# Norms of the memory branch and of the gating branch, rearranged in an encoder layer on eight cores

**Trace summary.** How to read it: one execution, slowest core, us unless ns; L and a number is a source line. 1 busy time by engine, 2 the same in 40 slices (tenths; PEclk the granted TensorE clock), 3 DMA queues, 4 the chain that set the end, 5 groups by cost and what they waited for, 6 DMA issues and landing times.

```text
span 2489.3 us, 35797 instructions; the slowest of 8 cores (2472.3 to 2489.3 us)
## 1 busy us (share of the span) xinstructions
PE 2395.5 (96%) x14700; PEld 1217.2 (49%) x14700; DVE 708.0 (28%) x1148; ACT 897.5 (36%) x1045; POOL 51.9 (2%) x101
## 2 busy tenths in 40 slices
PE   5999989999999979899999999999999999999998
PEld 2444446777777634344444444444444444444443
DVE  2666672111100343422222223422212212211221
ACT  3666548999999645111111112110011001001100
POOL 1000000000000000000000000000000000000000
PEclk8999999999999988799999999999999999999999
DMA  9999414001020211445434556434544453345442
GB/s 191 178 187 183 99 27 95 27 28 35 10 35 2 68 34 34 81 70 88 69 68 83 86 118 137 84 68 81 85 73 68 81 89 68 68 81 88 69 102 102
DMA packets 27568, 201.53 MB, mean 81 GB/s; under 512 B 2960, under 2 KB 3216, under 8 KB 15120
## 3 DMA queue, kind: packets, MB, share of 16 engines
q0 software_dynamic: 13968, 153.26, 36.6%
q1 hardware_dynamic: 13440, 45.97, 5.9%
HBM read 344.09 MB, written 8.39 MB: 142 GB/s over the span
## 4 chain that ended last, share of the span: by engine, by line
PE 75%; ACT 18%; DVE 3%; issue 2%; DMA 1%; POOL 0%; DVEq 0%; ACTq 0%; POOLq 0%
PE psum L284 73%; ACT arena L756 18%; DMA arena<-xT_all 1%; DVE arena L1025 1%; PE psum L310 1%; PE psum L287 1%; ACT L756 1%; PE psum L426 0%; DVE arena L1446 0%; DVE arena L1258 0%; DVE arena L1269 0%; DVE arena L1451 0%; POOL arena L1502 0%; DVE arena L1227 0%; DVE arena L1330 0%
## 5 line engine op out<-in xcount | busy, mean ns | idle before, releaser
L284 PE MATMUL psum<-arena 128*128 128x512 bf16 (+2 forms) x9764 | 2176.3, 379 | 70.2 <-DMA arena<-xT_all 19.2
L284 PEld LDWEIGHTS psum<-arena 128*128 128x128 bf16 (+1 forms) x9764 | 936.2, 100 | 1133.7 <-issue 177.9
L756 ACT ACTIVATE arena<-psum 128x1536 bf16<-128x1536 f32 (+3 forms) x628 | 636.4, 1127 | 1195.3 <-PE psum L284 1156.9
L1025 DVE TENSOR_TENSOR arena<-arena 128x512 bf16<-128x512 f32 (+5 forms) x478 | 314.3, 680 | 377.9 <-ACT arena L756 346.6
L1025 DVE TENSOR_TENSOR arena<-arena,psum 128x512 f32<-128x512 f32 x272 | 187.0, 687 | 773.1 <-PE psum L284 738.3
L426 PEld LDWEIGHTS psum<-arena 128*128 128x128 bf16 x4096 | 260.6, 97 | 82.7 <-issue 2.5
L426 PE MATMUL psum<-arena 128*128 128x129 bf16 x4096 | 289.6, 219 | 0.3 <-ACT arena L756 0.3
L756 ACT ACTIVATE arena<-arena 128x512 f32<-128x512 f32 (+6 forms) x180 | 158.6, 903 | 179.1 <-DVE arena L1025 98.4
L1197 DVE COPY arena<-psum 128x129 f32<-128x129 f32 x16 | 4.7, 292 | 395.0 <-PE psum L426 395.0
L756 ACT ACTIVATE arena<-psum,arena 128x256 f32<-128x256 f32 (+4 forms) x213 | 76.3, 435 | 46.1 <-PE psum L284 37.0
L756 ACT ACT_TABLE_LOAD x24 | 30.8, 1283 | 53.5 <-DMA arena<-xT_all 17.9
(11 more groups left out here) (42 smaller groups left out, 151.5 us busy)
## 6 DMA issues: line engine op xcount, KB each, us to landing
arena<-wp POOLq DMA_DIRECT2D x16, 2048.0 KB, 15.9
arena<-wup POOLq DMA_DIRECT2D x16, 2048.0 KB, 16.1
arena<-wdn POOLq DMA_DIRECT2D x16, 2048.0 KB, 15.7
arena<-xT_all POOLq DMA_DIRECT2D x30, 1024.0 KB, 12.1
arena<-wq SPq DMA_DIRECT2D x16, 512.0 KB, 14.2
arena<-xT_own SPq DMA_DIRECT2D x16, 512.0 KB, 4.0
arena<-wout POOLq DMA_DIRECT2D x4, 2048.0 KB, 17.4
arena<-xT_own SPq DMA_DIRECT2D x8, 1024.0 KB, 16.5
```

The source lines that it names most:

```text
L284: return pe.matmul(out, lhsT=lhsT, rhs=rhs, start=start, stop=stop)
L756: return act.activation(out=out, in_=in_, func=func, **kw)
L1025: return dve.tensor_tensor(out=out, in0=in0, in1=in1, op=op)
```

**Old kernel.**

| | before |
|---|---|
| median of 3 runs | 2480.56 us (2479.05 to 2780.83) |
| profiled execution, its time | 2490.79 us |
| span of the profiled core (core 7) | 2489.3 us |
| spans of the eight cores | 2472.3 to 2489.3 us |
| PE busy | 2395.5 us (96%) |
| ACT busy | 897.5 us |
| DVE busy | 708.0 us |
| POOL busy | 51.9 us |
| ACT table loads | 24, of 1283 ns each |

**Reference program.**

```python
def rms_norm(x, g):
    y = x * rsqrt(mean(x * x, -1) + EPS); return y * g          # EPS = 1e-6

h = rms_norm(x, norm_mix)                                       # x: 8192 x 2048
q, k, v, zg, qm, gate_logits = split(h @ w_in)
y_attn = self_attention(rope(norm(q)), rope(norm(k)), v) @ w_attn_o     # 8 heads, 2 kv heads
u, vv = split(gelu(zg)); vv = rms_norm(vv, sgu_g)               # 512 wide each
y_gmlp = (u * (w_s @ vv + b_s)) @ w_gmlp_o                      # per chunk of 128 tokens
mem_n = rms_norm(mem, mem_norm)                                 # mem: 256 x 2048
km, vm = split(mem_n @ w_mem_kv)                                # 512 wide each, 4 heads of 128
qm, km = rms_norm(qm, mq_g), rms_norm(km, mk_g)                 # per head
y_mem = (softmax(qm * 128**-0.5 @ km.T) @ vm) @ w_mem_o
g = sigmoid(gate_logits)                                        # three gates
x = x + (g_a * y_attn + g_g * y_gmlp + g_m * y_mem) @ w_out
x = x + square(relu(rms_norm(x, norm_ffn) @ w_ffn_up)) @ w_ffn_down
```

**Patch.** The memory tokens are also passed in natural order (`memN`, 2 x 128 x 2048). During attention units 12 to 15 DVE squares and sums them per token, POOL raises the mean to the power -0.5 (`mem_rs`), and DVE multiplies the transposed tokens by the gain alone. The token's scale is applied to projected rows: in the Square of the key norm and in its factor, and in the copy of the values. The ones-matmul `mem_stat`, ACT's squares and root and DVE's 16 products after attention are gone. The roots of the memory queries, memory keys and gMLP values become two POOL operations each (an addition and a power) and the reciprocals go; the constants 1/128 and 1/512 are folded into the scale of Exp and into `sgu`. `mem_proj`, `zu` and `k_mem_tr` are reordered on PE, with ACT and DVE to match. Three small hunks are left out: the declaration of the new input, a count of a constant, and the host's array.

```diff
@@ -201,16 +202,17 @@
 
     qmT = B(188, [4, 1024], BF16)
     wmkv = B(44, [16, 1024], BF16)
-    memT = B(76, [16, 256], F32)
+    memN, memN_sq = B(124, [2048], F32), B(132, [2048], F32)
+    memT = B(124, [8, 256], F32)
     uT = B(92, [4, 1024], F32)
-    memn = B(172, [16, 256], BF16)
-    msq = B(180, [16, 256], BF16)
-    m_sq, m_qn = B(132, [512], F32), B(134, [512], F32)
-    m_ss, m_sd, m_rs = B(136, [4], F32), B(136.25, [4], F32), B(136.5, [4], F32)
-    qmn = [B(137, [512], BF16), B(138, [512], BF16)]
+    memn = B(132, [16, 256], BF16)
+    mem_ss, mem_rs = small[:, 4:6], small[:, 6:8]
+    mem_ms, m_half = small[:, 8:10], small[:, 12:16]
+    m_sq, m_qn = B(76, [512], F32), B(78, [512], F32)
+    m_ss, m_rs = B(80, [4], F32), B(80.5, [4], F32)
+    qmn = [B(81, [512], BF16), B(82, [512], BF16)]
     gt1 = [B(196, [512], F32), B(200, [512], F32)]
     gt2 = [B(198, [512], F32), B(202, [512], F32)]
-    mrs, mrs2 = B(204, [256], F32), B(205, [256], F32)
     vg = [B(76 + 2 * i, [512], F32) for i in range(8)]
     pm_ = [B(172 + 2 * i, [2, 512], BF16) for i in range(8)]
     on = [B(64 + i, [512], BF16) for i in range(2)]
@@ -444,8 +446,6 @@
                     scores(ahead)
                     ahead += 1
                 m = values(g, u)
-            if g == (NS - 33) // GS:
-                m.then_inc(sg("v_half"), 1)
 
 
         def p3_mm(tt):
@@ -482,20 +482,13 @@
                 m = mm(bank(i % 2), wzu[:, c, j * 128:(j + 1) * 128], hT[:, c, t * 512:(t + 1) * 512], c == 0, c == 15)
             m.then_inc(sg("zu_mm"), 1)
 
-        def mem_stat():
-            w.wait_ge(sg("msq"), 4)
-            w.wait_ge(sg("at_cp"), 8)
-            for c in range(16):
-                i = mm(psum[:, 512 * 5:512 * 5 + 256], ones, msq[:, c], c == 0, c == 15)
-            i.then_inc(sg("mem_stat"), 1)
-
         def mem_proj(mt, half):
             w.wait_ge(sg("memn"), 16)
             w.wait_ge(sg("at_cp"), 8)
             w.wait_ge(sg("d_wmkv0"), 16)
             w.wait_ge(sg("d_wmkv1"), 16)
-            w.wait_ge(sg("mem_sd"), 1)
-            w.wait_ge(sg("nh_ps"), 8)
+            if half == 1:
+                w.wait_ge(sg("nh_ps"), 7 + mt)
             for c in range(16):
                 i = mm(bank((KMB, VMB)[half][mt]), memn[:, c, mt * 128:(mt + 1) * 128],
                        wmkv[:, c, half * 512:(half + 1) * 512], c == 0, c == 15)
@@ -527,19 +520,18 @@
                 o_tr(6)
                 o_tr(7)
             zu(i)
+        mem_proj(0, 0)
         p3_tr(6)
-        mem_stat()
         zu(4)
+        mem_proj(1, 0)
         p3_tr(7)
         zu(5)
-        mem_proj(0, 0)
+        k_mem_tr(0)
+        mem_proj(0, 1)
         zu(6)
-        mem_proj(1, 0)
+        k_mem_tr(1)
+        mem_proj(1, 1)
         zu(7)
-        mem_proj(0, 1)
-        mem_proj(1, 1)
-        k_mem_tr(0)
-        k_mem_tr(1)
 
 
         def m_scores(u):
@@ -881,12 +873,12 @@
                 w.wait_ge(sg("p3_mm"), n + 1)
             else:
                 w.wait_ge(sg("mem_proj"), n - 7)
+                w.wait_ge(sg("mem_rs"), 1)
             w.wait_ge(sg("nh_ss"), n)
-            ev(m_sq, bank(b), AF.Square).then_inc(sg("nh_sq"), 1)
-
-        def nh_root(n):
-            w.wait_ge(sg("nh_ss"), n + 1)
-            ev(m_sd, m_ss, AF.Sqrt, scale=1.0 / 128.0, bias=eps_col).then_inc(sg("nh_sd"), 1)
+            if n < 8:
+                ev(m_sq, bank(b), AF.Square).then_inc(sg("nh_sq"), 1)
+            else:
+                ev(m_sq, bank(b), AF.Square, scale=mem_rs[:, n - 8:n - 7]).then_inc(sg("nh_sq"), 1)
 
         def gelu_in(gi):
             if gi < 8:
@@ -900,59 +892,39 @@
             w.wait_ge(sg("gelu_in"), gi + 1)
             ev(gt2[gi % 2], gt1[gi % 2], AF.Sigmoid, scale=C2).then_inc(sg("gelu_sig"), 1)
 
-        def mem_sq(lo, hi):
-            w.wait_ge(sg("d_mem"), 16)
-            w.wait_ge(sg("o_tr"), 8)
-            for c4 in range(lo, hi):
-                ev(msq[:, 4 * c4:4 * c4 + 4], memT[:, 4 * c4:4 * c4 + 4], AF.Square).then_inc(sg("msq"), 1)
-
         gelu_in(0)
         gelu_sig(0)
         nh_sq(0, 6)
-        nh_root(0)
         nh_sq(1, 7)
-        nh_root(1)
         for i in range(1, 4):
             for tt in (2 * i, 2 * i + 1):
                 nh_sq(tt, 6 + tt % 2)
-                nh_root(tt)
             gelu_in(i)
             gelu_sig(i)
-            if i == 2:
-                mem_sq(0, 2)
-            elif i == 3:
-                mem_sq(2, 4)
-        w.wait_ge(sg("mem_stat"), 1)
-        ev(mrs, psum[:, 512 * 5:512 * 5 + 256], AF.Sqrt, scale=1.0 / D, bias=eps_col).then_inc(sg("mem_sd"), 1)
+        nh_sq(8, KMB[0])
         gelu_in(4)
         gelu_sig(4)
+        nh_sq(9, KMB[1])
         gelu_in(5)
         gelu_sig(5)
-        nh_sq(8, KMB[0])
-        nh_root(8)
+        w.wait_ge(sg("mem_proj"), 3)
+        ev(vm[:, 0], bank(VMB[0]), AF.Copy, scale=mem_rs[:, 0:1]).then_inc(sg("vm_cp"), 1)
         gelu_in(6)
         gelu_sig(6)
-        nh_sq(9, KMB[1])
-        nh_root(9)
+        w.wait_ge(sg("mem_proj"), 4)
+        ev(vm[:, 1], bank(VMB[1]), AF.Copy, scale=mem_rs[:, 1:2]).then_inc(sg("vm_cp"), 1)
         gelu_in(7)
         gelu_sig(7)
-        for mt in range(2):
-            w.wait_ge(sg("mem_proj"), 3 + mt)
-            ev(vm[:, mt], bank(VMB[mt]), AF.Copy).then_inc(sg("vm_cp"), 1)
 
 
         def m_exp(u):
             w.wait_ge(sg("m_scores"), u + 1)
-            ev(pm_[u], bank(MSB[u % 2], 2).rearrange("p (a b) -> p a b", b=512), AF.Exp, scale=SCALE).then_inc(sg("m_exp"), 1)
+            ev(pm_[u], bank(MSB[u % 2], 2).rearrange("p (a b) -> p a b", b=512), AF.Exp, scale=SCALE * 128.0).then_inc(sg("m_exp"), 1)
 
         def zv_sq(tt):
             w.wait_ge(sg("gelu"), 8 + tt + 1)
             w.wait_ge(sg("v_ss"), tt)
             ev(vsq, vg[tt], AF.Square).then_inc(sg("v_sq"), 1)
-
-        def zv_root(lo, hi):
-            w.wait_ge(sg("v_ss"), hi)
-            ev(vsd[:, lo:hi], vss[:, lo:hi], AF.Sqrt, scale=1.0 / 512.0, bias=eps_col).then_inc(sg("v_sd"), 1)
 
         def zv_gelu(tt):
             gelu_in(8 + tt)
@@ -978,7 +950,6 @@
         zv_sq(3)
         zv_gelu(6)
         zv_sq(4)
-        zv_root(0, 4)
         zv_gelu(7)
 
 
@@ -992,7 +963,6 @@
         zv_sq(5)
         zv_sq(6)
         zv_sq(7)
-        zv_root(4, 8)
         for it in range(32):
             for br in range(3):
                 if (it, br) != (0, 0):
@@ -1032,6 +1002,7 @@
         dve.memset(w32, 1.0 / 32.0).then_inc(sg("const"), 1)
         dve.memset(ones, 1.0).then_inc(sg("const"), 1)
         dve.memset(w32m, 1.0 / 32.0).then_inc(sg("const"), 1)
+        dve.memset(m_half, -0.5).then_inc(sg("const"), 1)
         dve.memset(V[:, :, 128:129], 1.0).then_inc(sg("const"), 1)
 
 
@@ -1209,6 +1180,24 @@
             tt_(o_tok.rearrange("p (t h) d -> p t h d", h=8)[:, 4 * qt:4 * qt + 4, h], o_raw[u % 2][:, :, lo:lo + 128],
                 bc(o_rec[u % 2].unsqueeze(2), [128, 4, 128]), ALU.mult).then_inc(sg("o_done"), 1)
 
+        def mem_squares(mt):
+            w.wait_ge(sg("d_mem"), 16 * (mt + 1))
+            own()
+            tt_(memN_sq, memN, memN, ALU.mult).then_inc(sg("mem_sq"), 1)
+            w.wait_ge(sg("mem_sq"), mt + 1)
+            dve.reduce_sum(out=mem_ss[:, mt:mt + 1], in_=memN_sq, axis=AX.X).then_inc(step.up(), 1)
+
+        def mem_root():
+
+            own()
+            dve.tensor_scalar(out=mem_ms, in0=mem_ss, scalar1=1.0 / D, scalar2=None, op0=ALU.mult).then_inc(sg("mem_ms"), 1)
+
+        def mem_gain(half):
+            w.wait_ge(sg("d_mem"), 16 * (half + 3))
+            for c in range(8):
+                dve.tensor_scalar(out=memn[:, 8 * half + c], in0=memT[:, c], scalar1=g_mem[8 * half + c], scalar2=None,
+                                  op0=ALU.mult).then_inc(sg("memn"), 1)
+
         q_copy(7)
         w.wait_ge(sg("rbc_sd"), 2)
         for o in range(2):
@@ -1217,6 +1206,15 @@
         for u in range(NU):
             for i in range(3 * u, min(3 * u + 3, 32)):
                 h_step(i)
+            if u == 12:
+                mem_squares(0)
+            if u == 13:
+                mem_squares(1)
+                mem_root()
+            if u == 14:
+                mem_gain(0)
+            if u == 15:
+                mem_gain(1)
             out_copy(u, 0)
             out_copy(u, 1)
             out_norm(u)
@@ -1227,9 +1225,10 @@
             dve.reduce_sum(out=m_ss, in_=heads(m_sq), axis=AX.X).then_inc(sg("nh_ss"), 1)
 
         def nh_apply(n, b, gain, out):
-            w.wait_ge(sg("nh_sd"), n + 1)
-            dve.reciprocal(out=m_rs, in_=m_sd).then_inc(step.up(), 1)
-            own()
+            w.wait_ge(sg("nh_rs"), n + 1)
+            if n >= 8:
+                dve.tensor_scalar(out=m_rs, in0=m_rs, scalar1=mem_rs[:, n - 8:n - 7], scalar2=None, op0=ALU.mult).then_inc(step.up(), 1)
+                own()
             for i in range(2):
                 k = tt_(heads(m_qn)[:, 2 * i:2 * i + 2], heads(bank(b))[:, 2 * i:2 * i + 2],
```

(70 more changed lines are left out.)

**After the run.** The edit saved 1.3% of the run time.

| | before | after |
|---|---|---|
| median of all 5 runs each | 2492.84 us | 2451.99 us |
| median of the 3 runs each that the ratio counts | 2480.56 us | 2451.70 us |
| fastest run | 2479.05 us | 2451.55 us |
| ratio after/before, 95% interval | | 0.987 (0.9821 to 0.9918) |
| spans of cores 0 to 5, profiled execution | 2472.3 to 2478.0 us | 2445.8 to 2450.5 us |

The kernel became about 1.3% faster. In some executions the cores of a die were granted a lower clock and the kernel took up to 2781 us; the ratio, the second row and every median further on leave these out.

What follows compares the result with a forecast made beforehand. The prediction took PE to bound the kernel over the whole span, though it waits right after attention. Its terms summed as 2480.6 - 24 + 3 = 2459.6 us; it predicted 2459 us, range 2447 to 2472.

Steps and rivals of the forecast that it cites:

- The work that leaves PE's path: Memory-token norm right after attention: moving it earlier saves at most 24 us, 17.5 us waits, the rest ones-matmul and clock.
- New waits: Around the cross-attention and at the norms' roots: new waits estimated at 3 us against the gain.
- The last GELU group right before the cross-attention: Before the cross-attention: its Sigmoid delays the first Exp; counted within the 3 us of new waits.
- POOL's pair: In the norms: POOL's addition and power replace 1.77 us between sum and reciprocal, duration unknown; within the 3 us.
- The second half of the gMLP input: In that stretch table loads go, but the waits are mostly DVE's list; nothing counted.
- The extra transfers and DVE work: During attention, bound by ACT with its list unchanged: they fit into its gaps, no cost counted.
- The way to a slower kernel: Ten norms in series on DVE: if POOL's addition and power take about 5 us, each lengthens about 3 us, about 2490 us.

**Why the prediction was right, and where a term was off.**

**What made the kernel faster.** All numbers are of core 0 unless another is named; the stage runs from PE's first matmul for the gMLP input after attention to the last transpose before the gates. In the kernel before PE stood 7.42 us until ACT had squared the memory tokens and 10.00 us until DVE had multiplied them by their scale, and it ran a ones-matmul between. With this work moved into the last attention units, PE passes the same eight groups of 16 matmuls without a wait, and the stage falls from 193.99 to 166.92 us, against a gain of 27.5 us between the fastest runs. That the moved memory norm is the cause is shown by taking the change apart: with the roots put back on ACT the kernel kept the gain (2452.76 us, stage 168.68 us), with only the roots moved to POOL and the memory norm left after attention it kept the waits (2472.88 us, waits of 6.39 and 10.00 us), and with the old order of the groups put back it took 2453.44 us. With PE made to wait for two loads in that place, and no other work added, it took 2475.36 us, close to the 2479.60 us of the kernel before.

**The work that leaves PE's path.** The forecast was at most 24 us, of which 17.5 us waits. Right: 17.4 us of waits went, and PE's busy part of the stage fell from 193.99 - 41.63 = 152.4 to 166.92 - 20.72 = 146.2 us, by 6.2 us, together 23.6 us. The 6.2 us are the ones-matmul and the clock. Lines by shape on core 0 of the kernel before, 898 to 908 us (busy us, mean ns, idle before):

```profile
L284 PE MATMUL psum<-arena 128*128 128x256 bf16 x16 | 3.6, 414 | 7.4 <-ACT arena L756 7.4
```

The ones-matmul was busy for 3.6 us; the other 2.6 us are matmuls that ran slower before, on balance. Windows of the same core, at that matmul and behind the next gap:

```profile
898.60:902.10 3.50, 3.50 (x17) 2.44 (x18) 0.00 (x0) 0.00 (x0) 0.00 (x0) 0.50 0.03 5
...
920.50:924.50 4.00, 4.00 (x10) 1.36 (x11) 0.00 (x0) 0.00 (x0) 0.00 (x0) 0.50 0.00 0
...
```

The granted clock is 0.50, the lower of the two levels (1.2 GHz), after PE had stood 7.42 and 10.00 us. After the change it is 1.00 from 840 to 960 us; behind the wait of 5.06 us at the gMLP value norm, which is left, it is 0.50 in that kernel too. Windows after:

```profile
840.00:960.00 120.00, 112.23 (x678) 55.80 (x676) 56.74 (x116) 45.21 (x62) 14.90 (x25) 1.00 0.29 53
...
971.30:975.30 4.00, 4.00 (x10) 1.41 (x11) 1.13 (x2) 0.00 (x0) 0.00 (x0) 0.50 0.89 184
...
```

The Trainium skill ("TensorE: Matmul & The Clock Gate", Part 1: The HAM clock gate) says that a monitor halves PE's clock according to how busy it has been; these rows agree.

**New waits.** The forecast put 3 us of new waits against the gain, and this was the step that failed, though the time stayed in the range (2459 us forecast, 2447 to 2472; 2452 measured). The last GELU group right before the cross-attention was expected to delay the first Exp, and POOL's pair (the addition and the power in place of a root) was to cost extra. PE's timeline around the cross-attention, before and then after:

```profile
944.83 9.66 PE L284 MATMUL psum<-arena 128*128 128x512 bf16 x44 [0.92 <-DVE arena L1274]
955.99 4.24 PE L284 MATMUL psum<-arena 128*128 128x512 bf16 x18 [1.50 <-DVE arena L1025]
...
988.28 0.83 PE L284 MATMUL psum<-arena 128*128 128x128 bf16 x8 [2.41 <-DVE arena L1348]
...
```

```profile
927.58 0.59 PE L286 MATMUL psum<-arena 128*128 128x512 bf16 x2 [0.43 <-ACT arena L748]
928.49 4.91 PE L286 MATMUL psum<-arena 128*128 128x512 bf16 x22 [0.32 <-ACT arena L748]
934.42 4.25 PE L286 MATMUL psum<-arena 128*128 128x512 bf16 x18 [1.02 <-DVE arena L995]
...
965.35 0.83 PE L286 MATMUL psum<-arena 128*128 128x128 bf16 x8 [1.11 <-DVE arena L1335]
...
```

Two new waits for ACT came, of 0.43 and 0.32 us, but the waits for DVE shrank: 0.43 + 0.32 + 1.02 = 1.77 us stand where 0.92 + 1.50 = 2.42 us stood. POOL's pair (0.23 and 1.04 us) keeps DVE waiting about 1.74 us in each of the ten norms, where ACT's root took 1.77 us in five of them and 0.49 us in the other five. PE waits for these norms only at the attention transposes, before and then after:

```profile
854.61 1.21 PE L287 MATMUL psum<-arena 128*128 128x128 bf16 x16 [1.55 <-DVE arena L1279]
...
```

```profile
857.42 1.21 PE L289 MATMUL psum<-arena 128*128 128x128 bf16 x16 [1.19 <-DVE arena L1273]
...
862.57 1.20 PE L289 MATMUL psum<-arena 128*128 128x128 bf16 x16 [0.27 <-DVE arena L1273]
...
868.04 1.20 PE L289 MATMUL psum<-arena 128*128 128x128 bf16 x16 [0.59 <-DVE arena L1273]
...
```

That is 0.5 us more, and with Sqrt back on ACT it is one wait of 1.56 us again. From 869 to 927 us PE does not wait for DVE at all, and a wait of 0.63 us at a memory-query transpose is gone. Together PE waited 0.8 us less where 3 us more had been put.

**The second half of the gMLP input.** The forecast counted nothing here. Also off: two waits there shrank from 2.41 to 1.11 us and from 6.34 to 5.06 us. Each lost 1.3 us, the length of one table load (1283 ns). With Sqrt back on ACT they are 2.42 and 6.35 us again. These two terms, 3.8 us and 2.6 us, less the 0.4 us by which the work that left stayed under 24 us, are the 6 us between the forecast gain of 21 us and the 27 us of the stage.

**The extra transfers and DVE work.** The forecast let attention hide them. Right: on the eight cores the stage starts 841.4 to 844.8 us after the span's start before, and 839.1 to 845.0 us after, so attention did not end later. The timeline of DVE after (core 2) shows the last sum, and the first eight products one unit later:

```profile
764.01 2.29 DVE L1188 TENSOR_REDUCE arena<-arena 128x1 f32<-128x2048 f32 x1
...
788.47 0.29 DVE L1168 COPY arena<-psum 128x129 f32<-128x129 f32 x1 [21.90 <-PE psum L428]
...
790.37 2.19 DVE L1198 TENSOR_SCALAR arena<-arena 128x256 bf16<-128x256 f32 x8
...
```

DVE then waits 21.90 us for the attention unit, so the added work fits many times over. The two loads of the tokens in natural order landed in 4.9 and 11.5 us on that core, and a unit lasts about 28 us.

**The way to a slower kernel.** If POOL's pair took 5 us, the ten norms in series on DVE were to bring the time to 2490 us. It did not come: the pair takes 0.23 + 1.04 = 1.27 us.

**What to carry to other kernels.**

When the engine that sets the time waits for a chain of small steps on other engines, look for a place earlier in the program where those engines have gaps, and move the chain there; a scale per row may then follow after the projection. Count such a wait at more than its length, since PE also came back at half the clock: waits put back into the changed kernel, 20.4 us on core 0, cost 25.4 us there, and on average of the eight cores 19.6 us cost 23.4 us. Do not count table loads or hand-overs on engines beside the path by their busy time: in the changed kernel fourteen more table loads, 18.0 us of ACT, cost 1.8 us. What they cost depends on what waits for them: with the memory norm still behind attention, moving the same roots off ACT shortened the stage by 6.8 us.

**What the runs showed of the hardware.**

POOL's power on 128x4 elements took 1.04 us and the addition before it 0.23 us. From the end of a norm's sum on DVE to the next step there the hand-over of a root took 1.74 us through POOL, and through ACT 1.77 us with a table load but 0.49 us without, as the next norm of the kernel before shows (DVE, core 0):

```profile
851.96 0.18 DVE L1231 RECIPROCAL arena<-arena 128x4 f32<-128x4 f32 x1 [1.77 <-ACT arena L756]
...
856.14 0.18 DVE L1231 RECIPROCAL arena<-arena 128x4 f32<-128x4 f32 x1 [0.49 <-ACT arena L756]
...
```

So here POOL's power was the slower root by itself and equalled ACT's only where ACT had to change tables. The two waits differ by 1.28 us. The Trainium skill ("ScalarE: Activation LUTs", What ACT_TABLE_LOAD costs) gives 1283 ns for the load, which every row here shows, and another 1380 ns for a drain with it, about 2.66 us in all; the handed-over root lost only the 1.28 us of the load, so here the measurement decides.
